# Two spans of keys and values computed among the fill units, ahead of attention, in an eight-core decoder layer

### Which function is being tuned?

```python
h = LN_1(alpha*h + 0.5*SwiGLU_1(h))
z = h @ w_in                    # attention q|k|v (3 groups x 8 heads x 64), HGRN2 q|f|i|g, two gates
o_att  = dilated_window_attention(rope(q), rope(k), v)   # groups (window, dilation): (128,1) (512,4) (2048,16)
o_hgrn = hgrn2_scan(...)
mix = (sigmoid(g_a) * (o_att @ w_pa) + sigmoid(g_b) * (o_hgrn @ w_pb)) @ w_o
h = LN_2(alpha*h + mix)
h = LN_3(alpha*h + 0.5*SwiGLU_2(h))
h = h + sigmoid(h @ w_pg) * (p @ w_pp)
```

### What was edited?

Two units (keys and values of group 2, first pair of heads) become "span" steps behind fill unit 3 and fill unit 9; each makes the first 512 slots in bank 0 or bank 1. ScalarE's copies out of these banks stand at the start of attention's program. Attention opens with both spans of group 1's keys and values; the weights of group 2 are then loaded again for the second spans. The ring places of weights shift by two, and some steps of the layer norm move.

```diff
+SPANS_AHEAD = 2
+FIRST_UNIT = FILL_BASE - OUT_UNITS - SPANS_AHEAD
+SPAN_BEHIND = (3, 9)
-STEPS += [("fill", n) for n in range(MIXED, FILL_UNITS)]
+for n in range(MIXED, FILL_UNITS):
+    STEPS += [("fill", n)] + [("span", x) for x, behind in enumerate(SPAN_BEHIND) if behind == n]
...
-DEVIATIONS = {61: (0,), LAST_STEP + 7: (1, 2)}
+DEVIATIONS = {61: (0,), LAST_STEP + 5: (1, 2)}
-ROWS = {63: 0, 64: 1, 65: 2, 66: 3, LAST_STEP + 8: 4, LAST_STEP + 9: 5}
-TURNED_AT = {0: (65, 66, 66, 67, 68, 68, 69, 70), 1: (88, 88, 90, 90, 92, 92, 94, 94), 2: KT * (len(STEPS) - 1,)}
+ROWS = {63: 0, 64: 1, 65: 2, 66: 3, LAST_STEP + 7: 4, LAST_STEP + 8: 5}
+TURNED_AT = {0: (65, 66, 66, 67, 68, 68, 69, 70), 1: (87, 87, 87, 87, 91, 91, 95, 95), 2: KT * (len(STEPS) - 1,)}
...
+            def span_step(at, n):
+                pe.wait_ge(out_free, 24 + n + 1)
+                kind, g = SPAN_UNITS[n]
+                project(pe, K, Piece(FIRST_UNIT + at, kind, (0, g), *spans(KEY_SLOTS[g])[0]), ps[SPAN_BANKS[n]]).then_inc(W.used, 1)
...
+SPAN_UNITS, SPAN_BANKS = PAIR_UNITS[:SPANS_AHEAD], (0, 1)
+OPENING_ORDER = {ATT_BASE + n: ATT_BASE + x for n, x in enumerate((2, 3, 0, 1))}
...
         if i == 0:
-            units = []
+            for n, (kind, g) in enumerate(SPAN_UNITS):
+                add(Piece(FIRST_UNIT + STEP_AT["span", n], kind, (i, g), *spans(KEY_SLOTS[g])[0]))
+            units = [next_unit() for _ in range(2)]
             for n in range(2):
-                for x in range(OPENING_UNITS):
-                    if n == 0:
-                        units.append(next_unit(splits=x == 0))
-                    elif x:
-                        order.append(("split", x + AHEAD))
-                    kind, g = PAIR_UNITS[x]
-                    add(Piece(units[x], kind, (i, g), *spans(KEY_SLOTS[g])[n]))
-                    if n and x:
-                        turn("q", x - 1)
-                    if (n, x) == (1, OPENING_UNITS - 1):
-                        turn("v", i, 0)
-                        turn("v", i, 1)
+                for unit_at, (kind, g) in zip(units, PAIR_UNITS[2:4]):
+                    add(Piece(unit_at, kind, (i, g), *spans(KEY_SLOTS[g])[n]))
+                    if n:
+                        turn("q", 0 if kind == "k" else 1)
+            for kind, g in SPAN_UNITS:
+                add(Piece(next_unit(), kind, (i, g), *spans(KEY_SLOTS[g])[1]))
+                if kind == "k":
+                    turn("q", 2)
...
-                act.wait_ge(main_done, p.mark + 1)
+                if p.mark < 0:
+                    W.done(act, p.unit, 0)
+                else:
+                    act.wait_ge(main_done, p.mark + 1)
                 bank = ps[MAIN[p.bank_use % 3]]
...
             def piece(p):
+                if p.mark < 0:
+                    return
+                if p.kind == "k" and p.index == (0, 1) and p.first:
+                    for low in K.low_ready:
+                        pe.wait_ge(low, 2 * KT // 2)
```

More of the change, by code:

```diff
@@ L61 @@
 FILL_BASE = 6 * (FFN_STEPS + 1)
-FIRST_UNIT = FILL_BASE - OUT_UNITS
+SPANS_AHEAD = 2
+FIRST_UNIT = FILL_BASE - OUT_UNITS - SPANS_AHEAD
 RAW_BEFORE = 2 * FT // RAW_SLOTS
@@ L68 @@
 RAW_FIRST = 2
+RAW_SHIFT = 3
 class Step:
@@ L106, in raw_place @@
         if u >= ATT_BASE:
-            s = u % RAW_SLOTS
+            s = (u + RAW_SHIFT) % RAW_SLOTS
             loads = RAW_BEFORE + ring_loads((s - RAW_FIRST) % RAW_SLOTS, len(STEPS)) + (u - ATT_BASE) // RAW_SLOTS + 1
@@ L121, in load @@
         if given is None:
-            sp.dma_start(place, self.dram[u, :, :]).then_inc(arrived, 16)
+            sp.dma_start(place, self.dram[OPENING_ORDER.get(u, u), :, :]).then_inc(arrived, 16)
         else:
@@ L340, in step_loads @@
     what, n = STEPS[at]
-    if what == "fill":
+    if what != "out":
         return 1
@@ L725, in load_step @@
                     W.load_step(sp, at, slice(0, DM), W.dram[FILL_BASE + n, :, :])
+                    return
+                if what == "span":
+                    W.load_step(sp, at, slice(0, DM), W.dram[ATT_BASE + n, :, :])
                     return
@@ L1438, in _ @@
                 W.wait(pe, FIRST_UNIT, at)
-                (out_step if what == "out" else fill_step)(at, n)
+                {"out": out_step, "fill": fill_step, "span": span_step}[what](at, n)
                 for part in TURNS_AT.get(at, []):
@@ L1514, in ring_slot @@
 def ring_slot(unit):
-    return (unit - FILL_BASE) % SLOTS
+    return (unit - FIRST_UNIT - OUT_UNITS) % SLOTS
 class Piece:
@@ L1526, in __init__, with number_pieces @@
         self.mark = self.bank_use = self.rope = None
-def number_pieces(pieces):
+def number_pieces(pieces, first=0):
     use = rope = 0
-    for mark, p in enumerate(pieces):
+    for mark, p in enumerate(pieces, first):
         p.mark, p.bank_use = mark, use
@@ L1690, in attention_schedule @@
                         order.append(("values", second))
-                    if step == 6:
+                    if step == (6 if i else 8):
                         turn("v", i, 0)
                         turn("v", i, 1)
-                    if step == 8:
+                    if step == (8 if i else 10):
                         turn("v", i, 2)
@@ L1713, in attention_schedule @@
                     order.append(("values", second))
-    return number_pieces(pieces), order, turns
+    return number_pieces(pieces, -SPANS_AHEAD), order, turns
 def attention_block(nc, K):
@@ L2364, in _ @@
                 act.wait_ge(main_done, DONE[TAIL_BASE + u - SLOTS])
-                tail_split_hi(act, K, u, W.hi[:, u, :])
+                tail_split_hi(act, K, u, W.hi[:, ring_slot(TAIL_BASE + u), :])
         @block.gpsimd
@@ L2493, in _ @@
             for u in range(2):
-                tail_split_lo(dve, K, u, W.hi[:, u, :], W.lo[:, u, :])
+                s = ring_slot(TAIL_BASE + u)
+                tail_split_lo(dve, K, u, W.hi[:, s, :], W.lo[:, s, :])
         @block.tensor
@@ L2634, in tail_raw @@
     if slot < RAW_SLOTS:
-        return K.W.raw[:, (TAIL_BASE + slot) % RAW_SLOTS, :]
+        return K.W.raw[:, (TAIL_BASE + RAW_SHIFT + slot) % RAW_SLOTS, :]
     slot -= RAW_SLOTS
@@ L2676, in sem @@
             return ctx.enter_context(nc.semaphore(f"tail_{n}"))
-        w_hi = [t[:, s, :] for t in (W.hi, K.hT_hi) for s in range(SLOTS)]
-        w_lo = [t[:, s, :] for t in (W.lo, K.hT_lo) for s in range(SLOTS)]
+        w_hi = [W.hi[:, ring_slot(TAIL_BASE + s), :] for s in range(SLOTS)] + [K.hT_hi[:, s, :] for s in range(SLOTS)]
+        w_lo = [W.lo[:, ring_slot(TAIL_BASE + s), :] for s in range(SLOTS)] + [K.hT_lo[:, s, :] for s in range(SLOTS)]
         T_hi, T_lo = sb("T_hi", [P, KT, OWN], F32R), sb("T_lo", [P, KT, OWN], F32R)
```

### What did one profiled run look like?

The page is one execution under the profiler, slowest core; times in us unless marked ns, Lnnn a source line. Parts: engine busy times, 40 slices in busy tenths (PEclk is TensorE's granted clock), DMA queues, the critical chain, the costliest instruction groups (busy, mean ns, idle before and its releaser), DMA issues.

```text
span 1315.5 us, 17534 instructions; the slowest of 8 cores (1311.6 to 1315.5 us)
## 1 busy us (share of the span) xinstructions
PE 1297.1 (99%) x6475; PEld 1077.6 (82%) x6475; DVE 768.9 (58%) x1082; ACT 572.6 (44%) x906; POOL 385.2 (29%) x278
## 2 busy tenths in 40 slices
PE   8999999999999999999999999999999999999997
PEld 7778888888888877888878897988888888877885
DVE  4964555445545588877793433325553442289986
ACT  4533333333333344446784323224432121387885
POOL 0746565565555103040144422232132000010000
PEclk9999999999999999999999999999999999999999
DMA  7243342333344799755663223214511012389993
GB/s 226 57 150 131 129 136 93 123 113 127 97 136 129 209 286 308 217 151 163 203 210 96 77 66 112 81 33 129 156 49 42 23 58 87 131 297 330 336 330 111
DMA packets 78148, 195.27 MB, mean 148 GB/s; under 512 B 9456, under 2 KB 13936, under 8 KB 78064
## 3 DMA queue, kind: packets, MB, share of 16 engines
q1 hardware_dynamic: 76624, 189.44, 45.7%
q10 hardware_dynamic: 1440, 4.72, 1.2%
HBM read 167.65 MB, written 26.48 MB: 148 GB/s over the span
## 4 chain that ended last, share of the span: by engine, by line
PE 83%; DVE 7%; DMA 4%; POOL 2%; ACT 2%; issue 2%; SPq 1%; DVEq 0%; ACTq 0%; POOLq 0%
PE bank L1573 23%; PE bank L165 15%; PE bank L166 15%; PE bank L167 15%; PE bank L2974 2%; PE bank L2978 2%; PE bank L2975 2%; DMA ffn_out_raw<-g_rows 1%; DVE hT_lo L2650 1%; PE bank L2578 1%; PE bank L2565 1%; DMA ffn_lo_raw<-in_xT 1%; DVE w_lo L2650 1%; DMA ffn_out_raw<-s_rows 1%; DVE w_lo L148 1%
## 5 line engine op out<-in xcount | busy, mean ns | idle before, releaser
L148 DVE TENSOR_TENSOR w_lo<-w_raw,w_hi 128x1024 fp32r<-128x1024 f32 (+1 forms) x106 | 123.7, 1173 | 128.8 <-ACT w_hi L1511 107.1
L165 PE MATMUL bank<-w_hi,hT_hi 128*128 128x512 f32 x436 | 172.0, 395 | 1.2 <-DVE hT_lo L1186 1.2
L167 PE MATMUL bank<-w_hi,hT_lo 128*128 128x512 f32 x436 | 170.0, 390 | 0.0
L166 PE MATMUL bank<-w_lo,hT_hi 128*128 128x512 f32 x436 | 169.7, 389 | 0.0
L1573 PE MATMUL bank<-hT_hi,w_hi 128*128 128x512 f32 (+2 forms) x448 | 160.1, 357 | 0.0
L1573 PE MATMUL bank<-hT_lo,w_hi 128*128 128x512 f32 (+2 forms) x448 | 158.2, 353 | 0.0
L1573 PE MATMUL bank<-hT_hi,w_lo 128*128 128x512 f32 (+2 forms) x448 | 157.4, 351 | 0.0
L165 PEld LDWEIGHTS bank<-w_hi,hT_hi 128*128 128x128 f32 x436 | 81.9, 188 | 19.6 <-issue 2.5
L1573 PEld LDWEIGHTS bank<-hT_hi,w_hi 128*128 128x128 f32 x448 | 84.4, 188 | 15.0 <-issue 4.7
L167 PEld LDWEIGHTS bank<-w_hi,hT_lo 128*128 128x128 f32 x436 | 81.8, 188 | 17.3
L166 PEld LDWEIGHTS bank<-w_lo,hT_hi 128*128 128x128 f32 x436 | 82.0, 188 | 16.3
(11 more groups left out here) (415 smaller groups left out, 2970.7 us busy)
## 6 DMA issues: line engine op xcount, KB each, us to landing
w_raw<-in_units SPq DMA_DIRECT2D x138, 512.0 KB, 4.7
acc<-in_units SPq DMA_DIRECT2D x36, 512.0 KB, 18.4
more_raw<-in_units SPq DMA_DIRECT2D x36, 512.0 KB, 18.2
g_rows<-ffn_tiles SPq DMA_DIRECT2D x43, 256.0 KB, 3.5
w_raw<-in_units SPq DMA_DIRECT2D x34, 256.0 KB, 6.6
s_rows<-ffn_s_tile SPq DMA_DIRECT2D x29, 256.0 KB, 2.0
w_raw<-s_rows SPq DMA_DIRECT2D x24, 256.0 KB, 4.1
w_raw<-g_rows SPq DMA_DIRECT2D x22, 256.0 KB, 6.8
```

The lines of the kernel that those rows point to most:

```text
L148: dve.tensor_tensor(self.lo[:, ring_slot(u), 0:width], tile, self.hi[:, ring_slot(u), 0:width].bitcast(F32), ALU.subtract).then_inc(self.r ...
L165: pe.matmul(out, s_hi, m_hi, start=start and x == 0, stop=False, skip_group_check=onto)
L166: pe.matmul(out, s_hi, m_lo, start=False, stop=False, skip_group_check=onto)
L167: last = pe.matmul(out, s_lo, m_hi, start=False, stop=stop and x == n - 1, skip_group_check=onto)
```

### How fast was the old version?

| | |
|---|---|
| median of three runs | 1315.92 us (1315.54 to 1316.72) |
| the profiled execution | 1317.33 us |
| its span (slowest core, core 7) | 1315.5 us |
| spans of the eight cores | 1311.6 to 1315.5 us |
| granted TensorE clock | 0.999 to 1.000 |
| busy: TensorE / VectorE / ScalarE / GpSimd | 1297.1 / 768.9 / 572.6 / 385.2 us |
| TensorE busy, 660 to 670 us | 8.41 us |
| TensorE busy, 680 to 690 us | 9.43 us |
| TensorE busy, 690 to 720 us | 30.00 us |

### What was expected?

The prediction took TensorE to bound the kernel. Two waits in attention's opening less the saved gaps, 5.0 + 1.3 - 3.4 = +2.9 us, gave 1318.8 us, range 1316.6 to 1321.4.

### Faster or slower?

Change in run time: +0.58%.

| | before | after |
|---|---|---|
| median device time | 1315.97 us (five runs, 1315.54 to 1316.72) | 1322.5 us (five runs, 1321.59 to 1326.91) |
| ratio | | 1.0058, 95% interval 1.0047 to 1.0069 |
| span of the slowest core in the profile | 1315.5 us | 1319.8 us |
| spans of the eight cores in the profile | 1311.6 to 1315.5 us | 1315.4 to 1319.8 us |
| granted TensorE clock, mean of a core | 0.999 to 1.000 | 0.997 to 0.999 |

The kernel became slower by 6.5 us, 0.5%. The whole interval lies above 1. The ratio equals that of the means of the five runs (1323.6 and 1316.0 us), which the two longest runs of the kernel after, 1325.11 and 1326.91 us, pull up. The profile of the kernel after was taken in the shortest of the five, 1321.59 us.

A forecast was written before the change was run, and what follows sets the result against it.

The forecast's parts named there:

- That TensorE bounds the kernel and the loss lies between the out steps and the opening of attention: Products unchanged in number; time moves only by TensorE's idle time between the last out step and attention's opening.
- The wait for bank 0: At attention's second opening piece, TensorE waits about 5.0 us until ScalarE has emptied the bank.
- The wait ahead of the fourth piece: In attention's opening, unit 4's split precedes the next bank emptying; TensorE waits about 1.3 us.
- The saving among the fill units: Among the 17 remaining fill units, span products give VectorE and ScalarE splitting time; 3.4 of 4.0 us gaps saved.
- The strongest way to the other side: ScalarE, relieved during spans, empties bank 0 before TensorE needs it; all gaps saved, about 1311.9 us; chance of faster 0.09.

### Why the direction was right and the size too small

The main cause is ScalarE's place for emptying the two banks that hold the spans. The copies stand at the start of attention's program, behind the layer norm's last eight parts, and TensorE needs bank 0 for its second opening piece: it stood idle for 4.04 us on the slowest core, and then ran at half clock for nearly 5 us. With these two copies moved among the fill units, and the order of all other work kept, the kernel took 1316.6 us instead of 1322.5, against 1316.0 us of the kernel before. The clock is what the forecast left out.

- **That TensorE bounds the kernel and the loss lies between the out steps and the opening of attention: held.** The stretch from the last out product to the end of the opening grew by 5.64 us in the mean of the cores; the rest of the kernel is the same, 581.22 against 581.30 us. That the time moves only by TensorE's idle time did not hold: the busy time grew too, by the clock.
- **The wait for bank 0, forecast at 5.0 us: right mechanism, close in size.** TensorE stood idle for 4.04 us there, and for 1.65 us just before, ahead of its first opening piece; together 5.7 us. The bank came free later than forecast, 9.4 us behind the end of the transposes (697.28 - 1.65 = 695.63, to 704.43 + 0.59 = 705.02) instead of 8.9, as ScalarE had waited 1.83 us for a weight load ahead of the layer norm's parts. The 1.65 us are no extra term: with that wait removed, the one for the bank grew to 5.8 us on the slowest core, as ScalarE empties the bank no earlier.
- **The wait ahead of the fourth piece, forecast at 1.3 us: held,** 1.10 us.
- **The clock behind the wait: not in the sum. This is the step that failed.** The forecast took an idle wait to cost only its own length, and gave no reason. Measured: granted clock 0.51 from 705 to 710 us: 18 products spaced 0.267 us instead of 0.147 us, 18 x 0.12 = 2.2 us on the slowest core. When 15 unused products filled the wait, the clock stayed at 1.00 and the stretch was 1.8 us shorter in the mean of the cores, though the useful products began as late as before; the kernel took 1321.6 us, with runs of 1320.35 to 1322.85 us. The Trainium skill, "TensorE: Matmul & The Clock Gate", Part 1, section "What's actually happening", has the array at 1.2 GHz when it has been idle and at 2.4 GHz when busy; by that rule a wait of this kind costs its own length and the slower products behind it, and the trace agrees, with 0.51 behind the wait and 1.00 where it was filled.
- **The wait ahead of the first piece: not foreseen.** The new opening order puts the waits for both opening units in front of the first piece, and ScalarE waited 1.83 us for the weights of one of them; why they came that late, no run shows. TensorE stood idle for 1.65 us on the slowest core. With each unit awaited only ahead of its own piece and the banks emptied as late as ever, the kernel took 1321.0 us. It is a cause of second rank, hidden behind the first.
- **The saving among the fill units, forecast at 3.4 us: right in kind, too large.** Read from the timelines it is 2.5 us in the changed kernel, and 2.6 us on the slowest core: 4.04 + 1.65 + 1.10 + 2.2 = 9.0 us of losses against a stretch longer by 82.34 - 75.97 = 6.4 us. With both the copies moved and the order mended it is 2.8 us; with 0.5 us more in the opening the stretch was 3.3 us shorter than before, and the kernel took 1312.9 us, 0.9979 of before (0.9969 to 0.9989).
- **The strongest way to the other side, that ScalarE would reach the copy in time: did not come about.** The relief during the spans is real (it waits for TensorE at 678 to 681 us) but it does not reach past the third group of the layer norm, which is transposed only behind the last step.

In the sum: 5.0 + 1.3 - 3.4 = +2.9 us was forecast; the slowest core shows 5.7 + 1.1 - 2.6 = +4.2 us of the same terms and 2.2 us of low clock on top, +6.4 us. Of the 3.5 us between, 2.2 us are the clock, 0.8 us the smaller saving, and 0.5 us the waits. The median moved by about as much, 6.5 us, though in the two profiled executions themselves (1317.33 and 1321.59 us) the difference is 4.3 us, as the work ahead of this stretch scatters. Why single runs go up to 1326.9 us, some 4 us above the median, stays open.

### What carries over to other kernels?

When a result is computed ahead and left in a bank, ask where in the emptying engine's own program the copy stands: the Trainium skill, "PSUM — Partial Sum Buffer", section "Engine vs sequencer instructions", calls ScalarE's queue strictly first in, first out, and the trace here agrees, with sums complete among the fill units and a copy at 704.43 us. On a kernel bound by TensorE, count an idle wait together with the slow products that may follow, not by its length alone: here the clock fell behind every wait of 3.4 us or more for the bank, and behind some of about 2 us. And mend a chain of waits from the one that ends last: mending the order took 1.1 us from the stretch while the bank came free late, and 3.4 us once it was emptied early.

### What did the runs show that was not expected?

- Waits of 3.4 to 4.0 us cost another 1.8 us in the mean of the cores in products at half clock, though on the slowest core TensorE had waited at most 1.0 us at a time before, and then 1.65 us. The same wait did not cost the same: five cores waited 4.02 to 4.04 us for the bank, and from the first piece on they took 40.4 to 41.4 us, against 39.1 us with the wait filled, so 1.3 to 2.3 us.
- Shorter waits did it too, on some cores: with the banks emptied early, the clock stayed at 1.00 on core 1, was 0.66 over 700 to 705 us on core 0 behind a wait of 1.84 us, and core 6 with a wait of 1.68 us ran at 1.00. It made 1.5 us of difference between cores of the same run. The length does not decide alone: in the changed kernel, core 2 waited 1.99 us ahead of its first piece and the piece ran at 1.00.
- Filling a wait with unused products takes the clock's part of the loss away and nothing else: 1.8 us of the 5.6.
